# Row-block first projection, vector-summed squares and a new tile order in a hybrid decoder layer

### What does this kernel compute?

```python
u = x @ w_in                                  # (320, 1024) @ (1024, 2560)
xa, gate_b, gate_c, xl, gl = split(u, 5)      # 512 columns each
ya = gate_b * dwconv3(gate_c * xa)
h  = rg_lru(dwconv4(xl) + bias)               # scan over positions, two 64x64 gates per head
yb = h * gelu(gl)
mix = concat(rms(ya), rms(yb)) @ w_out        # rms: x * rsqrt(mean(x*x) + eps) * gain
x = layer_norm(alpha * x + mix)
logits = x @ router_w + router_b              # top 4 of 32 experts, softmax of the four
x = layer_norm(alpha * x + sum_k gate_k * expert_k(x))   # clamped SwiGLU, 3 x 1024 x 1024 per expert
# outputs also: the last conv inputs and the last h of each sequence ("states")
```

### What was edited?

- The first group of `w_in` is loaded as eight row blocks of 256 KB, each with its own semaphore, and its matmuls run row block by row block into four open banks (4 to 7). The transposes of the small parameters stand after the fourth block and write bank 3.
- ScalarE issues its loads of gate weights, router and norm parameters after the small Exp and Ln for lambda, which wait for those transposes.
- VectorE adds the squares over the four channel blocks; TensorE's sum is one matmul per token tile.
- The convolution half of `w_out`, the norm and the routing take the tiles in the order 0, 2, 1.
- The transposes of the states move behind the second tile's logits, and ScalarE's copy and stores of them behind the last tile's logit parts.

```diff
+FIRST_BANKS = (4, 5, 6, 7)
+NORM_ORDER = (0, 2, 1)
...
                 if i == 0:
-                    first_col += 2 * P
-                    sp.dma_start(ring[:, s, :].rearrange("p (c n) -> p c n", n=CW)[:, :, 0:2 * P],
-                                 w_in_v[:, :, g * CW:first_col]).then_inc(S["first_cols"], 16)
+                    for c in range(CH):
+                        sp.dma_start(group[:, c, :], w_in_v[:, c, g * CW:(g + 1) * CW])\
+                            .then_inc(first_rows[c] if c < CH - 1 else slot_loaded[s], 16)
+                    continue
...
             act.dma_start(params[ROW_H0:ROWS, :], a["state_lru_h"][0]).then_inc(S["params_in"], 16)
+            act.wait_ge(S["lam_abs"], 1)
+            s_.activation(small[:, 1, :], small[:, 0, :], ACT.Exp, scale=-1.0).then_inc(S["lam_exp"], 1)
+            act.wait_ge(S["lam_w"], 1)
+            s_.activation(small[:, 3, :], small[:, 2, :], ACT.Ln).then_inc(S["lam_ln"], 1)
+
             act.wait_ge(S["bd_zero"], 1)
             for dst, name in ((wa_bd, "lru_wa"), (wi_bd, "lru_wi")):
...
-            s_.activation(tmp[:, :, 0:T], plain_a[:, :, 0:T], ACT.Square).then_inc(S["sqa_ok"], 1)
+            s_.activation(tmp[:, :, 0:T], plain_a[:, :, 0:T], ACT.Square).then_inc(S["squared"], 1)
...
-            logit_parts(0)
-            x1t(1)
-            logit_parts(1)
-            x1t(2)
-            logit_parts(2)
+            logit_parts(NORM_ORDER[0])
+            for t in NORM_ORDER[1:]:
+                x1t(t)
+                logit_parts(t)
+            send_states()
...
-            v.tensor_tensor(sq, mixT[:, CT:CH, :], mixT[:, CT:CH, :], ALU.mult).then_inc(S["sqb_ok"], 1)
+            settle(v.tensor_tensor(sq, mixT[:, CT:CH, :], mixT[:, CT:CH, :], ALU.mult))
+            v.reduce_sum(sq_sum[:, 0, :], sq.rearrange("p c t -> p t c"), AX.X).then_inc(S["sqb_ok"], 1)
...
             gated_a(3)
+            dve.wait_ge(S["squared"], 1)
+            v.reduce_sum(sq_sum[:, 1, :], sq.rearrange("p c t -> p t c"), AX.X).then_inc(S["sqa_ok"], 1)
...
-            residual(1)
-            affine(x, 1, P, "centred_ok", 1, "rstd_ok", x1_ok[1])
-            residual(2)
-            affine(x, 2, UT, "centred_ok", 2, "rstd_ok", x1_ok[2])
+            for i, t in enumerate(NORM_ORDER[1:]):
+                residual(t)
+                affine(x, t, TILES[t][1], "centred_ok", i + 1, "rstd_ok", x1_ok[t], NORM_ORDER)
             dve.wait_ge(S["router_in"], 32)
-            best_experts(0)
-            best_experts(1)
-            best_experts(2)
+            for t in NORM_ORDER:
+                best_experts(t)
...
-                    for j in range(CT):
-                        last = mm(bank[7][0:n, col + t:col + t + 1], tmp[:, j, t0:t0 + n], ones[:, 0:1],
-                                  start=j == 0, stop=j == CT - 1)
+                    last = mm(bank[7][0:n, col + t:col + t + 1], sq_sum[:, col // 3, t0:t0 + n], ones[:, 0:1],
+                              start=True, stop=True)
...
+            for c in range(CH):
+                pe.wait_ge(first_rows[c] if c < CH - 1 else slot_loaded[first_slot], 16)
+                for j in range(CT):
+                    last = mm(bank[FIRST_BANKS[j]][:, 0:T], w[:, c, j * P:(j + 1) * P], xT[:, c, :],
+                              start=c == 0, stop=c == CH - 1)
+                    if c == CH - 1:
+                        last.then_inc(S["proj_done"], 1)
+                if c == 3:
+                    by_channel()
...
-            for t in range(3):
-                if t:
-                    pe.wait_ge(S["lru_left"], (None, 1, 3)[t])
+            for i, t in enumerate(NORM_ORDER):
+                if i:
+                    pe.wait_ge(S["lru_left"], 3)
                 out_product(t, CONV_BANKS[t], 0, 3).then_inc(S["out_psum"], 1)
-                if t == 0:
-
-                    pe.wait_ge(S["states_ok"], 1)
-                    pe.wait_ge(S["lru_left"], 2)
-                    for j in range(CT):
-                        last = nc.tensor.transpose(bank[6][0:OUTS, j * P:(j + 1) * P], states[:, j, 0:OUTS],
-                                                   ident[:, :])
-                    last.then_inc(S["states_psum"], 1)
...
-            x1t(2)
-            router(2)
-            logit_sum(2)
+            first, second, third = NORM_ORDER
+            x1t(first)
+            router(first)
+            x1t(second)
+            logit_sum(first)
+            router(second)
+            logit_sum(second)
+            states_rows()
+            x1t(third)
+            router(third)
+            logit_sum(third)
```

More of the change, by code:

```diff
@@ L132, in hybrid_layer @@
         states_out = carve(OUTS, CW)
+        sq_sum = carve(P, 2, T)
         mixT = sb("mixT", [P, CH, T])
@@ L177, in hybrid_layer @@
         S = {n: sem(n) for n in (
-            "first_cols params_in gatew_in router_in ln1_in ln2_in "
+            "params_in gatew_in router_in ln1_in ln2_in "
             "ident_ok four_ok consts_ok pads_ok bd_zero hist_ok "
@@ L181, in hybrid_layer @@
             "proj_done xl_ok gl_ok c_ok bank_dve plain_ok xc_ok gates_psum sig_ok gelu_in gelu_t ath_ok one_m mult_ok "
-            "x_scaled h_ok sqb_ok rmsb_psum rmsb_in rmsb_ok yb_ok conv_ok gained_ok sqa_ok rmsa_psum rmsa_in rmsa_ok "
+            "x_scaled h_ok sqb_ok rmsb_psum rmsb_in rmsb_ok yb_ok conv_ok gained_ok squared sqa_ok rmsa_psum rmsa_in rmsa_ok "
             "cv_ok states_ok states_psum states_sb states_dma "
@@ L194, in hybrid_layer @@
         x_in, x1_ok, ln2_ok = ([sem(f"{n}{t}") for t in range(3)] for n in ("x_in", "x1_ok", "ln2_ok"))
+        first_rows = [sem(f"first_rows{c}") for c in range(CH)]
         half_used = [sem(f"half_used{m}") for m in range(3)]
@@ L228, in _ @@
             for i, (g, s) in enumerate(IN_GROUPS[:3]):
-                first_col = g * CW
+                group = ring[:, s, :].rearrange("p (c n) -> p c n", n=CW)
                 if i == 0:
-                    first_col += 2 * P
-                    sp.dma_start(ring[:, s, :].rearrange("p (c n) -> p c n", n=CW)[:, :, 0:2 * P],
-                                 w_in_v[:, :, g * CW:first_col]).then_inc(S["first_cols"], 16)
+                    for c in range(CH):
+                        sp.dma_start(group[:, c, :], w_in_v[:, c, g * CW:(g + 1) * CW])\
+                            .then_inc(first_rows[c] if c < CH - 1 else slot_loaded[s], 16)
+                    continue
                 if i == 1:
                     sp.wait_ge(S["params_in"], 16 * 11)
-                sp.dma_start(ring[:, s, :].rearrange("p (c n) -> p c n", n=CW)[:, :, first_col - g * CW:CW],
-                             w_in_v[:, :, first_col:(g + 1) * CW]).then_inc(slot_loaded[s], 16)
+                sp.dma_start(group, w_in_v[:, :, g * CW:(g + 1) * CW]).then_inc(slot_loaded[s], 16)
             for s in range(3):
@@ L456, in _ @@
                     .then_inc(S["ln1_in"], 16)
[L458 to L461, removed]
             for j in range(CT):
                 act.wait_ge(S["proj_done"], j + 1)
-                s_.copy(xl_pad[:, j, HIST:S0], bank[j][:, 0:SEQ])
+                s_.copy(xl_pad[:, j, HIST:S0], bank[FIRST_BANKS[j]][:, 0:SEQ])
                 s_.copy(xl_pad[:, j, S0:FW].rearrange("p (b s) -> p b s", s=SEG)[:, :, HIST:SEG],
-                        bank[j][:, SEQ:T].rearrange("p (b s) -> p b s", s=DS)).then_inc(S["xl_ok"], 1)
+                        bank[FIRST_BANKS[j]][:, SEQ:T].rearrange("p (b s) -> p b s", s=DS)).then_inc(S["xl_ok"], 1)
             for j in range(CT):
@@ L515, in _, with send_states @@
             s_.activation(rms[0:UT, 5:6], rms[0:UT, 5:6], ACT.Sqrt).then_inc(S["rmsa_ok"], 1)
[L517 to L527, removed]
+            def send_states():
+                act.wait_ge(S["states_psum"], 1)
+                s_.copy(states_out, bank[6][0:OUTS, :]).then_inc(S["states_sb"], 1)
+                act.wait_ge(S["states_sb"], 1)
+                for name, col, n in (("prompt_conv_a", OUT_PA, 2), ("prompt_conv_b", OUT_PB, 3),
+                                     ("prompt_lru_h", OUT_PH, 1),
+                                     ("sample_conv_a", OUT_SA, 16), ("sample_conv_b", OUT_SB, 24),
+                                     ("sample_lru_h", OUT_SH, 8)):
+                    dst = a[name][0]
+                    if "conv" in name:
+                        dst = dst.rearrange("b k c -> (b k) c")
+                    act.dma_start(dst, states_out[col:col + n, :]).then_inc(S["states_dma"], 16)
             def x1t(t):
-                act.wait_ge(S["x1t_psum"], t + 1)
+                act.wait_ge(S["x1t_psum"], NORM_ORDER.index(t) + 1)
                 if t < 2:
@@ L541, in logit_parts @@
                 n = TILES[t][1]
-                act.wait_ge(S["part_psum"], t + 1)
+                act.wait_ge(S["part_psum"], NORM_ORDER.index(t) + 1)
                 if t < 2:
@@ L548, in logit_parts @@
                         .then_inc(S["part_ok"], 1)
```

(94 more changed lines are left out.)

### Where does the old version spend its time?

One profiled execution on the slowest core, in us unless ns is written; L12 is line 12 of the kernel. 1 busy time (PEld: TensorE's weight loads), 2 busy tenths in 40 slices (PEclk: granted clock), 3 DMA queues, 4 the chain that ended last, 5 costly groups with the idle time before them and its releaser, 6 DMA issues.

```text
span 1162.6 us, 14222 instructions
## 1 busy us (share of the span) xinstructions
PE 1086.0 (93%) x5219; PEld 436.7 (38%) x5220; DVE 513.0 (44%) x763; ACT 198.5 (17%) x322; POOL 338.2 (29%) x260
## 2 busy tenths in 40 slices
PE   7999947999999999999999999999999999999993
PEld 5766422333333333333333333333333333333330
DVE  4236386444444444444444444444444444444445
ACT  1151041111111111111111111011111111111111
POOL 2001131333333333333333333333333333333331
PEclk9999967999999999999999999999999999999997
DMA  9923233999999859999999999999999999999971
GB/s 319 358 73 145 77 114 102 429 426 429 428 428 427 366 219 427 428 430 426 429 427 429 427 429 427 429 428 428 428 428 429 427 429 427 429 428 429 427 334 45
DMA packets 41130, 423.29 MB, mean 364 GB/s; under 512 B 7839, under 2 KB 10015, under 8 KB 16542
## 3 DMA queue, kind: packets, MB, share of 16 engines
q1 hardware_dynamic: 36112, 421.15, 86.5%
q10 hardware_dynamic: 2766, 1.69, 0.5%
q0 software_dynamic: 2240, 0.30, 0.2%
HBM read 421.69 MB, written 1.42 MB: 364 GB/s over the span
## 4 chain that ended last, share of the span: by engine, by line
PE 61%; DMA 32%; DVE 4%; issue 1%; ACT 1%; SPq 0%
PE bank L1193 39%; DMA ring<-in_exp_w_up 31%; PE bank L1042 8%; PE bank L1229 5%; PE bank L1062 3%; PE bank L1146 3%; PE bank L1163 1%; ACT area L593 1%; PE bank L1250 1%; DMA ring<-in_w_in 1%; PE bank L1205 1%; PE bank L1155 0%; DVE area L960 0%; PE bank L1217 0%; PE bank L1023 0%
## 5 line engine op out<-in xcount | busy, mean ns | idle before, releaser
L1193 PE MATMUL bank<-ring,area 128*64 128x512 f32 x3168 | 713.9, 598 | 17.0 <-ACT area L593 8.9
L1193 PEld LDWEIGHTS bank<-ring,area 128*64 128x64 f32 x3168 | 225.0, 137 | 457.8 <-issue 427.6
L943 DVE TENSOR_TENSOR area<-bank,area 128x512 f32<-128x512 f32 (+1 forms) x204 | 128.4, 684 | 400.4 <-PE bank L1229 393.0
L382 POOL TENSOR_TENSOR bias_parts<-area,zero_col 2x1024 bf16<-2x1024 f32 x34 | 64.1, 1887 | 618.4 <-PE bank L1205 612.4
L886 DVE TENSOR_SCALAR member<-iota_s,unit_base,area 128x64 bf16<-128x64 f32 x99 | 130.1, 1367 | 0.0
L1229 PE MATMUL bank<-area 64*128 64x512 f32 (+1 forms) x396 | 98.8, 615 | 0.8 <-ACT area L599 0.8
L1042 PE MATMUL bank<-xT,ring 128*128 128x320 f32 x320 | 90.1, 442 | 2.6 <-DMA ring<-in_w_in 2.6
L393 POOL TENSOR_TENSOR bias_parts<-area,bias_parts 2x1024 bf16<-2x1024 f32 x34 | 78.8, 2317 | 4.9
L385 POOL TENSOR_TENSOR area<-area,bias_parts 2x1024 f32<-2x1024 f32 x34 | 72.6, 2136 | 5.2 <-POOL bias_parts L382 0.5
L589 ACT ACTIVATE area<-area 128x512 f32<-128x512 f32 x33 | 20.8, 631 | 311.4 <-DVE area L951 311.4
L1042 PEld LDWEIGHTS bank<-xT,ring 128*128 128x128 f32 x320 | 62.1, 195 | 28.9 <-issue 4.5
(11 more groups left out here) (225 smaller groups left out, 549.8 us busy)
## 6 DMA issues: line engine op xcount, KB each, us to landing
ring<-in_exp_w_gate SPq DMA_DIRECT2D x64, 2048.0 KB, 21.2
ring<-in_exp_w_up SPq DMA_DIRECT2D x64, 2048.0 KB, 22.6
ring<-in_exp_w_down SPq DMA_DIRECT2D x64, 2048.0 KB, 20.7
ring<-in_w_in SPq DMA_DIRECT2D x4, 2048.0 KB, 15.8
ring<-in_w_out SPq DMA_DIRECT2D x2, 2048.0 KB, 7.8
ring<-in_w_in SPq DMA_DIRECT2D x2, 1024.0 KB, 11.2
x<-in_x_prompt SPq DMA_DIRECT2D x2, 512.0 KB, 4.0
out_y_prompt<-area SPq DMA_DIRECT2D x2, 512.0 KB, 3.1
```

The lines of the kernel that those rows point to most:

```text
L382: g.tensor_tensor(bias_parts[0:2, :, :], whole, zero, ALU.add).then_inc(S["high_ok"], 1)
L943: last = v.tensor_tensor(total[0:n, t, cols], src, total[0:n, t, cols], ALU.add)
L1193: last = mm(bank[b][side * UT:(side + 1) * UT, :], lhsT, w[:, c, side * HALF:(side + 1) * HALF], start=m == 2 and hf == 0 and c == 0, stop ...
```

### How long did it take before?

| | |
|---|---|
| median of 3 runs | 1163.84 us (1163.27 to 1166.18) |
| profiled execution, time | 1164.26 us |
| its span in the profile | 1162.6 us |
| PE, busy | 1086.0 us (93%) |
| DVE, busy | 513.0 us (44%) |
| ACT, busy | 198.5 us (17%) |
| POOL, busy | 338.2 us (29%) |
| DMA, over the span | 364 GB/s |

### What was predicted before the run?

TensorE, busy almost without a gap from 11.8 to 146 us, then VectorE through norm and routing, were taken to set the pace. 1.7 + 3.4 + 7.0 - 1.8 = 10.3 us gained, so 1153.5 us, range 1149.5 to 1159.

### Did it help?

Faster: a run takes 0.68% less time than it did.

| | before | changed |
|---|---|---|
| median of 8 runs | 1165.37 us | 1156.10 us |
| lowest and highest | 1163.27 to 1166.18 us | 1155.36 to 1161.78 us |
| profiled execution, its span | 1164.26 us, 1162.6 us | 1158.03 us, 1156.4 us |

The ratio of the times is 0.9932, with a 95% interval of 0.9917 to 0.9946: 6.3 to 9.7 us faster, 7.9 us by the ratio and 9.3 us by the medians. The changed kernel's profiled execution lies 1.9 us above its median, so its trace shows less of the gain than most executions had.

The account below looks back on a forecast made before the run.

Parts of the forecast that it names:

- The expert stage moves as a block with its start: Expert stage, from 184 us at 28 us a unit: every load waits for an earlier product, so it shifts with its start.
- 1.7 us from the earlier start: First projection: matmuls wait until 11.81 us for 1 MB of weights; with row blocks they start with xT's copies, 1.7 us gained.
- 3.4 us from the squares: Squares, twice on TensorE's path: 24 small matmuls of 2.40 us become six of 0.55 us, 3.4 us gained.
- 7.0 us from the tile order: Norm and routing: with the 64-row tile second, VectorE's 22.4 us become about 12.5 us, large products end 3.0 us later; gain 7.0 us.
- 1.8 us given back: Ahead of the expert stage: GpSimd's 9.4 us bias split moves beside VectorE's splitting of x and slows some operations; 1.8 us charged.
- Gate weights too late, the way to slower: Gate weights, loaded behind the large transfers, land some 15 us after their use at 52 us: 1169 us; chance of slower 0.05.

### Why was the prediction right, with two terms off in size?

The changed kernel took 1156.1 us in the median, 0.9932 of the time before; 1153.5 us with a range of 1149.5 to 1159 us was forecast. The main cause of the gain is work and waiting taken off TensorE's path ahead of the norm. With the squares summed by TensorE again the kernel took 0.9971 of the time before, so VectorE's sums are worth 4.5 us; with the first projection loaded and ordered as before it took 0.9966, so the row blocks are worth 4.0 us. Together that makes 8.5 us, which is the measured 7.9 us within its interval (6.3 to 9.7 us). Both intervals (0.9957 to 0.9986 and 0.9955 to 0.9977) lie clear of the changed kernel's (0.9917 to 0.9946); each of the two prices is still uncertain by some 2 us, so 1 or 2 us may come from elsewhere.

1. **The expert stage moves as a block with its start: nearly right.** From its start to the end of the span the kernel before took 978.4 us and the changed one 977.7 us; runs with one part undone took 977.6 to 983.3 us. The spread of some us is in the stage itself, partly in its first unit, whose products up to the up product took 14.3 to 18.2 us with TensorE at different granted clocks.

2. **1.7 us from the earlier start: too small.** The prediction counted only the wait for the first weights. It left out that the 16 matmuls behind that wait took 7.11 us, 0.44 us each, where later ones take 0.27 us. In five of six traces with row blocks the idle time was about 1.0 us behind an unbroken row of transposes; in four of these the 32 first matmuls took 8.88 us, 0.28 us each, from the start, in the fifth 10.32 us. They began at 10.0 to 10.75 us instead of 11.81 us, and the first group of these four traces ended 3.6 to 4.4 us ahead of before. So start and rate together gave 4.0 us. In the profiled run of the change the second tile of x came late, TensorE stood still for 1.33 us among the transposes, and the 32 matmuls took 11.21 us from 11.61 us on: the single trace shows 0.4 us where the timed runs have 4.0 us.

   The slow rate is TensorE's clock. With the first projection as before, the granted clock reads 0.50, the lower level of 1.2 GHz, from 11.66 to 15.07 us, behind 2.40 us in which TensorE stood still; matmuls start 0.53 us apart there and 0.27 us apart from then on. The trace of the kernel before holds no clock record ahead of 17.01 us, and that of the change none ahead of 16.36 us; the profile's views print 1.00 for such time, which is no measurement. At these two times, too, the matmuls go from 0.53 to 0.27 us apart. In the four traces with full rate from the first matmul the record of the upper level begins at 8.9 to 9.4 us, among the transposes. The Trainium skill's page TensorE: Matmul & The Clock Gate (What's actually happening) gives TensorE 1.2 GHz when idle and 2.4 GHz when busy; the matmuls of 0.53 against 0.27 us agree with that factor. Two of the six traces with row blocks had the slow rate all the same (up to 13.4 and 16.4 us), and why the clock rises early in one execution and late in another is not shown.

3. **3.4 us from the squares: right, and a little small.** 2.40 us became 0.71 us, twice. By the prediction's own figures, 0.55 us for the six matmuls that are left, the term would have been 3.7 us; the 3.4 us that it wrote down are what the trace shows. In the run with TensorE's squares put back the granted clock also fell to 0.66 behind the second set, to the 1.2 GHz level for a part of that stretch, and the 80 matmuls that follow took 1.7 us more; in the trace of the kernel before it did not. That run's time was 4.5 us above the changed kernel. VectorE's sums took 2.34 us each, not the 1.5 us assumed, and went into waits: VectorE's idle time of 3.29 us ahead of the last gated tile shrank to 0.60 us, and TensorE never waited for a sum.

4. **7.0 us from the tile order, 1.8 us given back: both wrong.** The prediction took 22.4 us of VectorE's work and struck out a residual and an affine. But VectorE does the same work in any order. The 22.4 us held some 5 us in which GpSimd's split of the biases slowed small operations: 2.80 instead of 1.28 us for an affine, 1.17, 1.53 and 1.35 us instead of 0.18 us for casts. The trace of the kernel before has them as follows:

```profile
152.98 2.80 DVE L816 SCALAR_TENSOR_TENSOR x<-x,rstd,ln_b 64x1024 f32<-64x1024 f32 x1
...
156.62 1.17 DVE L837 CAST area<-area 128x4 f32<-128x4 uint32 x1
...
158.55 1.35 DVE L842 CAST chosen<-area 128x32 bf16<-128x32 f32 x1
...
160.62 1.53 DVE L837 CAST area<-area 128x4 f32<-128x4 uint32 x1
```

From the first residual to the last choice the changed kernel took 25.2 us instead of 29.5 us. With the order undone alone it took 25.6 us; with the early store of the states alone put back, 29.4 us. So the late store did this, by moving the split on, and behind the choices the split took 3.0 us back: last choice to expert stage was 21.9 us, and 18.9 us with the states early. In time neither shows clear of the noise: 0.9943 (0.9926 to 0.9959) with the order undone, 0.9930 (0.9913 to 0.9946) with the states early, against 0.9932 (0.9917 to 0.9946). The net of the term, from first residual to expert stage, was about 1 us, not 5.2 us: 48.7 us before, 47.1 to 48.5 us with a mean of 47.8 us in four traces with the new code. The order's own saving was eaten as well: VectorE's affine of the 64-row tile now fell beside GpSimd's norm of tile 0 (3.25 us; 1.28 us with the order undone), and the last choice waits for its logits in either order (1.65 and 1.49 us).

5. **Gate weights too late, the way to slower: it did not happen, but the margin shrank.** ScalarE issued those loads from 24 us on, and then stood 15.5 us in the issue of one 16 KB load, so that its copies of the first group began at 44.9 us, about 13 us behind the group. TensorE had no gap at the gates' products. With the side loads issued early the copies began at 26.5 us and the time did not differ (0.9944, intervals overlapping).

That the sum was near the measurement is in part luck: an underrated start (4.0 instead of 1.7 us) made up for half of an overrated order (about 1 instead of 5.2 us net).

### What carries over to other kernels?

When operations of one engine are longer in one place than the same operations elsewhere, look for a neighbour engine at work beside them before counting that time as gained by a new order: moving the neighbour moves the loss. A wait at the start of a matmul run costs more than its length if the matmuls behind it run at the lower clock level; price both from the rows, and take a granted clock of 1.00 at the start of a kernel for measured only where the matmuls' own rate bears it out. A part's worth is better read from timed runs with that part undone than from the difference of two traces, since one trace may hold an unlucky start.

### What did the runs show of the hardware?

- VectorE's sum over four blocks, 1280 elements per partition read with a stride of 320, took 2.34 us; a product of the same 1280 elements took 1.49 us.
- A VectorE operation on 128x4 elements took 1.75 us instead of 0.23 us beside a GpSimd operation on only two partitions (2x1024). With that operation cut to 2x16 elements it took 0.23 us.
- Behind 24 small matmuls that fill 2.40 us (128x1 each) TensorE's granted clock fell to the lower level in one trace (0.66 over 113.9 to 118.0 us), with no idle time ahead of it; in the trace of the kernel before it did not.
- At the start of the kernel TensorE's matmuls of 128x320 started 0.53 us apart up to 17.0, 16.4, 13.4 and 15.1 us in four of eight traces, and 0.27 us apart from there on; at the same times the trace's record of the upper clock level begins. In the other four that record begins at 8.9 to 9.4 us, and the matmuls are 0.27 us apart from the second on.
- ScalarE's issue of one 16 KB load spread over 128 partitions took 15.5 to 17.7 us when issued from 24 to 28 us on (five traces), and 2.9 to 3.3 us when issued from 8 to 9 us on (three traces); the DMA engines were busy in both stretches, and the reason is not shown. ScalarE's timeline in the changed kernel:

```profile
27.74 15.48 ACTq L461 DMA_DIRECT2D router_b<-in_router_b  x1
...
44.87 0.37 ACT L469 COPY area<-bank 128x256 f32<-128x256 f32 x1 [19.25 <-issue]
```
